# A recurrent branch beside attention: moving sigmoids, an added one, scans and rounding within the mixer's second half

## What was changed

ScalarE's sigmoid of gate_b (eight pieces in one instruction) moves from behind the r and i sigmoids to the end of the ga pieces, in two halves; six of the eight pieces of gate_a's sigmoid move there too. VectorE no longer multiplies sqrt by (1 + decay); it multiplies the gated input by (1 + decay) while the pa pieces run. The first three recurrences move into the pa loop, and the bringing of weight quarters (`lo.to`) is laid out anew: its last bound within the pa loop is 47 where it was 45 (two quarters more), and then goes one quarter after each of recurrences 4, 5, 6. The products with gelu run ahead of the remainders, in pairs, and the rounding of y_b to `yb_hi` moves from VectorE to ScalarE, behind gelu pieces 4 to 7. Behind the last remainder the next bound of `lo.to` is 57 where the last before it was 54 (before: 57 behind 56).

```diff
@@ -331,6 +331,8 @@
         tanh_ok = sem("tanh_ok")
         sqrt_ok = sem("sqrt_ok")
         yb_ok = sem("yb_ok")
+        yb_made = sem("yb_made")
+        yb_rounded = sem("yb_rounded")
         merged = sem("merged")
         silu_ok = sem("silu_ok")
         hid_ok = sem("hid_ok")
@@ -858,20 +860,22 @@
                 act.activation(xcT[:, c, :], lru[:, c, 0:T], ACT.Identity, bias=col[:, C_CB + l, c:c + 1],
                                scale=col[:, C_CONV + CONV * l, c:c + 1]).then_inc(conv_begun, 1)
 
+            def gate_sigmoid(l, name, gate, k0, k1):
+                for k in range(k0, k1):
+                    b, n = place[(l, name, k)]
+                    act.wait_ge(work_free[b], n + 1)
+                return act.activation(gate[:, k0:k1, :], gate[:, k0:k1, :], ACT.Sigmoid)
+
             def gates(l):
 
                 if l == 0:
                     act.wait_ge(decays_ok, 1)
-                act.wait_ge(work_free[place[(l, "ga", KT - 1)][0]], place[(l, "ga", KT - 1)][1] + 1)
-                act.wait_ge(work_free[place[(l, "ga", KT - 2)][0]], place[(l, "ga", KT - 2)][1] + 1)
-                act.activation(gate_a[:, :, :], gate_a[:, :, :], ACT.Sigmoid).then_inc(sig_ga, 1)
+                gate_sigmoid(l, "ga", gate_a, 6, 8).then_inc(sig_ga, 1)
                 for c in range(KT):
                     act.wait_ge(ri_done, KT * l + c + 1)
                     act.activation(rT[:, c, :], quad[c % 4][:, 0:T], ACT.Sigmoid, bias=col[:, C_RG + l, c:c + 1])
                     act.activation(lru[:, c, CONV - 1:], quad[c % 4][:, T:2 * T], ACT.Sigmoid,
                                    bias=col[:, C_IG + l, c:c + 1]).then_inc(sig_ri, 1)
-                act.activation(gate_b[:, :, :], gate_b[:, :, :], ACT.Sigmoid).then_inc(sig_gb, 1)
-
                 for c in range(KT):
                     if c % 2:
                         hi.to(phase_q[(l, "mix")] + 41 + c // 2 + 1)
@@ -881,6 +885,11 @@
                 for c in range(KT):
                     act.wait_ge(tanh_ok, KT * l + c + 1)
                     act.activation(rT[:, c, :], rT[:, c, :], ACT.Sqrt).then_inc(sqrt_ok, 1)
+
+            def round_yb(l, p):
+
+                act.wait_ge(yb_made, 4 * l + p + 1)
+                act.activation(yb_hi[:, 2 * p:2 * p + 2, :], xcT[:, 2 * p:2 * p + 2, :], ACT.Copy).then_inc(yb_rounded, 1)
 
             def mixer(l):
                 qk_norm(l)
@@ -907,6 +916,12 @@
                         exps(l, s)
                     if 0 <= s - 1 < KT:
                         conv_begin(l, s - 1)
+                    if g == 2 * KT + 4:
+                        gate_sigmoid(l, "gb", gate_b, 0, 4)
+                    if g == 2 * KT + 5:
+                        gate_sigmoid(l, "gb", gate_b, 4, 8).then_inc(sig_gb, 1)
+                    if g == 2 * KT + 6:
+                        gate_sigmoid(l, "ga", gate_a, 0, 6)
                 hi.to(phase_q[(l, "mix")] + 36 + 5)
                 gates(l)
                 for j in range(KT):
@@ -914,6 +929,8 @@
                     wait_full(act, l, "lg", j)
                     ins = act.activation(glgT[:, j, :], bank_of(l, "lg", j)[:, 0:T], ACT.Gelu_apprx_tanh)
                     taken(ins, l, "lg", j)
+                    if j >= 4:
+                        round_yb(l, j - 4)
                 for k in range(KT):
                     hi.to(phase_q[(l, "mix")] + 60 + k + 6)
                     norm_piece(3 * l + 1, k)
@@ -1795,18 +1812,28 @@
                     else:
                         ins.then_inc(conv_done, 1)
 
-            def recurrence(l):
-                for c in range(KT):
-                    if c >= 4:
-                        lo.to(phase_q[(l, "mix")] + 45 + c - 3)
-
-                    dve.wait_ge(sqrt_ok, KT * l + c + 1)
-                    step(dve.scalar_tensor_tensor(out=rT[:, c, :], in0=decayT[:, c, :], scalar=1.0, in1=rT[:, c, :],
-                                                  op0=ALU.add, op1=ALU.mult))
-                    step.settle()
-                    step(dve.tensor_tensor(rT[:, c, :], rT[:, c, :], lru[:, c, CONV - 1:], ALU.mult))
-                    step.settle()
-                    step(dve.tensor_tensor_scan(xcT[:, c, :], decayT[:, c, :], rT[:, c, :], 0.0, ALU.mult, ALU.add))
+            def scan(l, c):
+                dve.wait_ge(sqrt_ok, KT * l + c + 1)
+                step(dve.tensor_tensor(rT[:, c, :], rT[:, c, :], lru[:, c, CONV - 1:], ALU.mult))
+                step.settle()
+                step(dve.tensor_tensor_scan(xcT[:, c, :], decayT[:, c, :], rT[:, c, :], 0.0, ALU.mult, ALU.add))
+
+            def scan_input(l, c):
+                dve.wait_ge(decay_ok, KT * l + c + 1)
+                step(dve.scalar_tensor_tensor(out=lru[:, c, CONV - 1:], in0=decayT[:, c, :], scalar=1.0,
+                                              in1=lru[:, c, CONV - 1:], op0=ALU.add, op1=ALU.mult))
+
+            def made(l, p):
+                for j in (2 * p, 2 * p + 1):
+                    bk, n = place[(l, "lg", j)]
+                    dve.wait_ge(work_free[bk], n + 1)
+                    ins = dve.tensor_tensor(xcT[:, j, :], xcT[:, j, :], glgT[:, j, :], ALU.mult)
+                ins.then_inc(yb_made, 1)
+
+            def yb_remainder(l, p):
+                dve.wait_ge(yb_rounded, 4 * l + p + 1)
+                k = slice(2 * p, 2 * p + 2)
+                dve.tensor_tensor(yb_lo[:, k, :], xcT[:, k, :], yb_hi[:, k, :].bitcast(F32), ALU.subtract).then_inc(yb_ok, 2)
 
             def mixer(l):
                 qk_norm(l)
@@ -1830,22 +1857,38 @@
                 for k in range(0, KT, 2):
                     split_pair(yaT, ya_hi, ya_lo, k, ya_split)
                 for j in range(KT):
-                    lo.to(phase_q[(l, "mix")] + min(36 + j + 5, 45))
+                    lo.to(phase_q[(l, "mix")] + (36 + j + 5 if j < 4 else 45 if j < 6 else 40 + j))
                     wait_full(dve, l, "pa", j)
                     if j == 0:
                         dve.wait_ge(sig_ga, l + 1)
                     taken(dve.tensor_tensor(gate_a[:, j, :], gate_a[:, j, :], bank_of(l, "pa", j)[:, 0:T], ALU.mult), l, "pa", j)
                     dve.wait_ge(sig_ri, KT * l + j + 1)
                     step(dve.tensor_tensor(lru[:, j, CONV - 1:], lru[:, j, CONV - 1:], xcT[:, j, :], ALU.mult))
-                recurrence(l)
-                step.settle()
-                for j in range(KT):
-                    lo.to(phase_q[(l, "mix")] + 44 + j + 5)
-                    bk, n = place[(l, "lg", j)]
-                    dve.wait_ge(work_free[bk], n + 1)
-                    step(dve.tensor_tensor(xcT[:, j, :], xcT[:, j, :], glgT[:, j, :], ALU.mult))
-                    if j % 2:
-                        split_pair(xcT, yb_hi, yb_lo, j - 1, yb_ok)
+                    step.settle()
+                    if j:
+                        scan_input(l, j - 1)
+                    if j == KT - 1:
+                        scan_input(l, j)
+                    step.settle()
+                    if j >= 5:
+                        scan(l, j - 5)
+                for c in range(3, KT):
+                    scan(l, c)
+                    if 4 <= c < KT - 1:
+                        lo.to(phase_q[(l, "mix")] + 44 + c)
+                step.settle()
+                made(l, 0)
+                lo.to(phase_q[(l, "mix")] + 51)
+                made(l, 1)
+                lo.to(phase_q[(l, "mix")] + 52)
+                yb_remainder(l, 0)
+                lo.to(phase_q[(l, "mix")] + 53)
+                made(l, 2)
+                yb_remainder(l, 1)
+                lo.to(phase_q[(l, "mix")] + 54)
+                yb_remainder(l, 2)
+                made(l, 3)
+                yb_remainder(l, 3)
                 dve.wait_ge(sig_gb, l + 1)
                 for j in range(KT):
                     lo.to(phase_q[(l, "mix")] + 52 + j + 5)
```

## The computation

```python
u = rmsnorm(h) @ w_in                                  # q | k | v | lx | lg | ga | gb
y_a = sliding_window_attention(q, k, v, ...)
xc = causal_conv(lx, width 4) + conv_b
r, i = sigmoid(block_diag(xc, w_rg)), sigmoid(block_diag(xc, w_ig))   # 16 blocks of 64
a = exp(-8 * r * softplus(-lam))
s = sqrt(1 - a * a) * (i * xc)
state[t] = a[t] * state[t - 1] + s[t]                  # along the tokens
y_b = state * gelu(lg)
merged = sigmoid(ga) * (y_a @ w_proj_attn) + sigmoid(gb) * (y_b @ w_proj_lru)
h = h + merged @ w_out
```

## Baseline

| | before |
|---|---|
| median of 3 runs | 1763.43 us (1762.44 to 1765.26) |
| profiled execution | 1762.81 us, span 1760.9 us, mean granted clock 0.989 |
| TensorE matmul busy | 1686.2 us (96%) |
| VectorE busy | 1081.3 us (61%) |
| ScalarE busy | 884.2 us (50%) |
| DMA | 486.05 MB, mean 276 GB/s |

### Profiler output for the unedited kernel

One profiled execution on the slowest core, in us unless ns is written; L12 is line 12 of the kernel. 1 busy time (PEld: TensorE's weight loads), 2 busy tenths in 40 slices (PEclk: granted clock), 3 DMA queues, 4 the chain that ended last, 5 costly groups with the idle time before them and its releaser, 6 DMA issues. The chain is left out here.

```text
span 1760.9 us, 27258 instructions
## 1 busy us (share of the span) xinstructions
PE 1686.2 (96%) x10214; PEld 1301.0 (74%) x10215; DVE 1081.3 (61%) x1670; ACT 884.2 (50%) x1333; POOL 20.1 (1%) x51
## 2 busy tenths in 40 slices
PE   9999899999999999998999999999999998999978
PEld 8888899999998988986556565556655566655557
DVE  7696876656678885955555545555456554455536
ACT  6778453433456768334544444444445454354434
POOL 4000000000000000000000000000000000000000
PEclk9999999999999999999999999999999999999999
DMA  8333444535544432515999969999799998799971
GB/s 338 146 134 115 162 186 169 214 144 199 208 149 164 156 133 107 222 49 208 422 419 421 420 262 418 421 421 419 304 375 421 418 422 365 307 420 420 420 296 49
DMA packets 61887, 486.05 MB, mean 276 GB/s; under 512 B 6832, under 2 KB 9152, under 8 KB 10944
## 3 DMA queue, kind: packets, MB, share of 16 engines
q1 hardware_dynamic: 61584, 484.09, 68.4%
q10 hardware_dynamic: 176, 0.15, 0.0%
HBM read 483.15 MB, written 1.07 MB: 275 GB/s over the span
## 5 line engine op out<-in xcount | busy, mean ns | idle before, releaser
L2099 DVE TENSOR_TENSOR w_lo<-raw,w_hi 128x1024 fp32r<-128x1024 f32 x336 | 396.1, 1221 | 238.8 <-ACT w_hi L974 230.6
L974 ACT ACTIVATE w_hi<-raw 128x1024 fp32r<-128x1024 f32 x336 | 336.3, 1051 | 179.2 <-DMA raw<-in_moe_w 179.1
L478 DVE TENSOR_TENSOR w_lo<-raw,w_hi 128x1024 fp32r<-128x1024 f32 x236 | 284.3, 1220 | 107.8 <-ACT w_hi L473 106.3
L1125 PE MATMUL work<-x_r,w_hi 128*128 128x256 f32 x1024 | 298.7, 292 | 11.4 <-DVE w_lo L478 10.8
L1126 PE MATMUL work<-x_r,w_hi 128*128 128x256 f32 x1024 | 291.2, 284 | 0.0
L1127 PE MATMUL work<-x_r,w_lo 128*128 128x256 f32 x1024 | 291.1, 284 | 0.0
L473 ACT ACTIVATE w_hi<-raw 128x1024 fp32r<-128x1024 f32 x236 | 241.6, 1048 | 67.6 <-PE acc L1127 28.9
L1125 PEld LDWEIGHTS work<-x_r,w_hi 128*128 128x128 f32 x1024 | 197.9, 193 | 19.6 <-issue 17.0
L1457 PE MATMUL acc<-raw,bias 128*64 128x512 f32 x896 | 204.6, 598 | 0.0
L1125 PE MATMUL work<-w_hi,bias_r 128*128 128x512 f32 x448 | 183.0, 408 | 20.7 <-DVE w_lo L2099 13.0
L1126 PEld LDWEIGHTS work<-x_r,w_hi 128*128 128x128 f32 x1024 | 198.0, 193 | 1.0 <-issue 0.7
(11 more groups left out here) (341 smaller groups left out, 2588.0 us busy)
## 6 DMA issues: line engine op xcount, KB each, us to landing
raw<-in_moe_w SPq DMA_DIRECT2D x336, 1024.0 KB, 9.9
raw<-in_mix_w SPq DMA_DIRECT2D x33, 2048.0 KB, 7.8
raw<-in_dense_w SPq DMA_DIRECT2D x21, 2048.0 KB, 8.7
raw<-in_ple_w SPq DMA_DIRECT2D x4, 2048.0 KB, 10.3
raw<-in_mix_w SPq DMA_DIRECT2D x4, 512.0 KB, 7.0
areaK<-in_ple_p SPq DMA_DIRECT2D x2, 1024.0 KB, 8.8
hT<-in_xT SPq DMA_DIRECT2D x4, 256.0 KB, 6.1
gate_b<-bias_line SPq DMA_DIRECT2D x1, 1024.0 KB, 5.7
```

Of the source, the lines that this page charges most:

```text
L478: eng.tensor_tensor(unit(w_lo, g), raw_part(g), unit(w_hi, g).bitcast(F32), ALU.subtract).then_inc(split_ok, 1)
L974: act.activation(w_hi[n % UNITS_HELD][:, :], heavy_quarter(where, j), ACT.Copy).then_inc(m_hi_ok, 1)
L1125: pe.matmul(out, stat[0], move[0], start=start, stop=False, skip_group_check=True)
L2099: dve.tensor_tensor(w_lo[u][:, :], heavy_quarter(where, n % HEAVY_C), w_hi[u][:, :].bitcast(F32), ALU.subtract).then_inc(m_split, 1)
```

## Timing with the edit

The kernel now needs 1.0% less time.

The kernel took 1745.36 us as the median (1743.82 to 1748.18, 4 runs) against 1763.38 us for the kernel before on the same chip: a ratio of 0.9898, 95% interval 0.9881 to 0.9915. That is 18.0 us less. The profiled execution took 1744.68 us, with a span of 1742.7 us where it was 1760.9 us.

What follows compares the result with a forecast made beforehand. TensorE was taken to set the pace of the mixer's second half; per layer 7.4 + 1.9 + 0.3 (earlier y_b split) - 1 = 8.6 us, 17 us in all, giving 1746.5 us, range 1742 to 1755.

Steps and rivals of the forecast that it cites:

- The stop and its clock: Second lg piece, layer 0: TensorE's 5.2 us wait for a weight remainder and the slow clock behind go, 7.4 us gained.
- Its reason: In the pa loop: two more remainders and three recurrences moved there should remove the 5.2 us stop and slow clock.
- its way to the other side: VectorE brings a quarter or first pb piece over 5 us late in both layers: about 1768 us; slower has chance 0.03.
- The sigmoids: Ahead of pa: six gate_a pieces and the table load go under the ga matmuls, removing TensorE's 1.9 us wait.
- The new wait of 1 us a layer at the first pb evacuation: Three quarters in a row, where one stood, ahead of the first pb evacuation: 1 us of new wait.
- The experts did not only shift: Experts' stage: predicted only to shift, as its routing follows the mixer; no gain or loss was counted.
- the sum of 17 us: Both layers' mixers: 8.6 us gained in a layer, layer 1 running the same program, 17 us in all.

Runs made afterwards that it cites:

- all of the order: The kernel before, with two more weight remainders within the pa loop and two more put behind the last split of y_b: 1757.90 us, ratio 0.9960.

## Looking back

### Why the prediction was right, and which of its steps were not

Three of the mixer's products matter here: pa, lg and pb, in this order, each made in eight pieces. For each quarter of weights VectorE makes a remainder that TensorE needs; ScalarE takes each lg piece with a gelu, and VectorE splits y_b, made from lg, for pb. Two lengths are used. The stage goes from ScalarE's evacuation of the last ga piece to VectorE's adding of the last out piece: 110.1 us before and 100.3 us after, in either layer. The tail is what follows it in layer 1, to the end of the span.

The measured time is 1745.36 us, 18.0 us less than before; 1746.5 us was predicted, with a range that holds the result. The main cause of the gain: TensorE no longer waits for VectorE at the second lg piece, since the remainder for it is now made while pa runs, at 177.28 us behind one recurrence, and not at 189.84 us behind four. And the stop doesn't come back at pb, since VectorE's chain from the last pa piece to the last split of y_b went from 33.1 to 24.2 us (7 weight remainders in it in place of 11, and less work of VectorE's own). The earlier sigmoids have no part in that chain, which took 24.2 us with them late again too; they give their 2.1 us a layer ahead of pa. The second gelu came 10.33 us behind the first before and 2.88 us after, which is 7.45 us a layer (7.25 us in layer 1). With only the remainders of the pa loop put back behind it each stage was 5.0 us longer and the kernel took 1755.83 us.

- **The stop and its clock were sized rightly.** 7.4 us a layer were read from two gelus; 7.45 and 7.25 us came. Before, the granted clock was 0.71 over 190 to 200 us (0.50 over 191 to 195 us, the first matmuls behind the stop), and after 1.00. The Trainium skill, in TensorE: Matmul & The Clock Gate, HAM oscillation, says that idle gaps of TensorE, when long enough, let its clock fall to 1.2 GHz and that work behind such a gap starts slow. The traces agree: the clock came to 0.50 behind 5.2 us of idle, and behind 3.23 us in the kernel before with two remainders moved; it stayed at 1.00 behind 0.95 us.
- **Its reason was half of the matter.** The prediction gave two more remainders and three recurrences in the pa loop as what removes the stop. With only the two remainders moved the kernel took 1763.14 us, ratio 0.9998: VectorE's chain was shorter by these two only (30.9 us), and 4.4 us of waits with a clock of 0.66 over 210 to 220 us stood in the first pb piece instead. That comes near to what the prediction gave as its way to the other side, VectorE late for pb with a slow clock behind; the rest of the change is what avoids it. Two more remainders behind the split of y_b, which it counted as a cost, made the chain 28.6 us and the time 1757.90 us, 4.4 us a layer less than before. And the three recurrences are worth nothing beside the lighter work: with them behind the pa loop again the kernel took 1744.37 us, its stage 100.35 us as it was. VectorE's lighter work (one plus decay off the recurrence, rounding on ScalarE) is worth 1.17 us a layer: without it the kernel took 1747.92 us.
- **The sigmoids were sized rightly.** 1.9 us a layer was forecast. From the last ga evacuation to the first pa piece's taking it was 12.20 us before and 10.12 us after, 2.1 us less, and with the sigmoids late again each layer was 2.1 us longer (the kernel took 1747.52 us, with a tail shorter by 1.8 us). The Trainium skill, in ScalarE: Activation LUTs, What ACT_TABLE_LOAD costs, gives a table load as 1283 ns; the trace has 1.28 us. The load stood at 152.13 us, ahead of the sigmoids that TensorE waited for, and now begins at 139.92 us, under the ga matmuls.
- **The new wait of 1 us a layer at the first pb evacuation did not come.** Three remainders do stand there in a row, for 3.49 us, and VectorE takes the first pb piece out of its bank from 209.31 to 209.72 us. The third piece, which needs this bank, began at 209.78 us. The last matmul of the second began at 209.61 us, and matmuls follow each other by 0.12 us, so VectorE was all but in time: the passage cost some 0.15 us (starts 0.17 and 0.22 us apart). That term missed by nearly 1 us a layer, some 2 us in all.
- **The experts did not only shift.** The tail grew from 984.1 to 986.1 us. This took back the 2 us that the missing wait had left, so the sum of 17 us met the measured 18.0 us partly by luck, by two errors of opposite sign.

The difference of the two profiled spans, 18.2 us, is made up so: 0.4 us ahead of the stage of layer 0, 9.7 us in it, 0.3 us between the stages, 9.7 us in that of layer 1, less 1.9 us in the tail. Within layer 0's stage, 2.1 us are of the sigmoids, 7.45 us of the stop, 0.2 us of the passage to pb.

Of the tail's 1.9 us, 1.4 us are lost up to the experts' first combination (35.8 us behind the last out piece before, 37.2 us after). The windows there, of the kernel before and then of the kernel after, at the same work:

```profile
785.00:787.00 2.00, 1.41 (x10) 1.42 (x10) 0.62 (x4) 1.50 (x3) 0.00 (x0) 0.82 0.00 0
802.00:804.00 2.00, 2.00 (x7) 1.58 (x7) 2.00 (x3) 1.42 (x2) 0.00 (x0) 0.66 0.91 242
```

```profile
765.00:767.00 2.00, 1.53 (x8) 1.53 (x8) 0.51 (x3) 1.40 (x2) 0.00 (x0) 0.50 0.00 0
782.00:784.00 2.00, 2.00 (x6) 1.52 (x5) 2.00 (x3) 1.04 (x2) 0.00 (x0) 0.50 0.74 168
```

In these two windows TensorE's clock had fallen earlier and rose later against the same work; between them, over 771 to 774 us, it was the other way (0.87, where it was 0.65 over 791 to 794 us before). Over eight kernels whose code there is the same, that way took 35.8 to 37.5 us and the whole tail 984.1 to 989.4 us, in one profiled execution each. So the 1.9 us can't be charged to the change, and no run separates the change's part from chance.

What stays open: all of the order (4.4 us a layer), the sigmoids (2.1 us) and the lighter load (1.2 us) add up to 7.7 of 9.7 us. The other 2 us a layer weren't isolated. The kernel before with all of the order still waited 0.9 us for the last lg piece's remainder and 2.1 us for the split of y_b. So the new order of gelu products and remainders is the candidate, and it wasn't run by itself; the three recurrences ahead, beside the heavier work, are another.

### What to carry to other kernels

When a stop is read off the waits, measure also the whole chain of the engine that causes it, up to the next place where it must deliver: if that chain is full, a reordering moves the stop to its end, and it pays only together with work that leaves the chain at either end. The Trainium skill, in Perfetto Trace Analysis, Optimization Strategy, says that the most contended engine can change over a kernel's regimes, and the trace agrees: here VectorE's 61% over the span was 9.73 of 10 us in the stretch that set the time. For effects near 1 us in a long kernel, a stage between two fixed instructions (here alike in both layers to 0.2 us or better in every kernel) shows what medians with a tail that varies by 5 us can't.

### What was not expected of the hardware

- A stop may be moved at no gain and no loss to a tenth of a per cent: 5.2 us of idle with a clock of 0.71 over the 10 us around its end, against 5.3 us in three pieces, the longest 3.23 us, with 0.66. A wait of 3.25 us cost 5.0 us in all, and one of 0.95 us left the clock at 1.00.
- The clock can fall when the wait is over. With the remainders late again TensorE's wait of 3.25 us ended at 186.26 us; the granted clock was still 1.00 over 182 to 186 us, 0.78 over 186 to 188 us and 0.50 over 188 to 190 us, while the matmuls ran.
- The same code behind a mixer that ended at another moment took 984.1 to 989.4 us, a spread of 5 us or 0.5%. That is more than the early sigmoids (4.2 us in both layers) or the lighter load (2.3 us) are worth.
